# Later steps of preparation inside the scan: other ticks, other buffers, VectorE's part cut in pieces

## What was changed

`SA` and `RH` become rings of 24 chunk slots: chunk `pos` of pair `p` sits in slot `(9p + pos) % 24`. The steps prepared in the scan move to ticks 3, 6, 8, 11, 14 and 17. VectorE's part of a step ahead of its masks is split into five functions, which are issued at two or three ticks (`decays_summed`, `decays_centred`, `keys_by_rates`, `keys_by_decays`, `between_middles`); ScalarE's exponents are issued among its stage work. The mask of the key products and these products themselves move ahead of the last duo's stage of their tick. The two turns of a pair's inverses are issued apart for pairs 1 and 3. The blocks of pairs 2 and 3 are turned in ticks 9 and 18. Room for the rings comes from a key buffer of two slots in place of three, one half of `DGM`, and from `RR`, `RE` and one constant, which are laid over buffers that are free or, for `bd`, no longer loaded; `WO` lies in other places.

```diff
+RINGED = 8 * STEP
...
+ringed = lambda p, pos: (p * NU + pos) % RINGED
...
-        m["KR"] = sb("KR", [P, 3, 2, SC])
+        m["KR"] = sb("KR", [P, 2, 2, SC])
...
-        m["SA"], m["RH"] = sb("SA", [P, 2, NU, 2, CH]), sb("RH", [P, 2, NU, 4 * HD])
+        m["SA"], m["RH"] = sb("SA", [P, RINGED, 2, CH]), sb("RH", [P, RINGED, 4 * HD])
...
-        m["RR"], m["PRD"] = sb("RR", [P, 3, 2, CH]), g["PRD"]
+        q_and_k0 = [g["Q"].rearrange("p j n -> p (j n)")[:, u * 2 * CH:(u + 1) * 2 * CH] for u in range(2)] + [g["K0"][:, T - 2 * CH:T]]
+        m["RR"], m["PRD"] = [a.rearrange("p (z n) -> p z n", z=2) for a in q_and_k0], g["PRD"]
...
-        m["WO"] = rows(pair(m["SA"], 0), 2) + rows(pair(m["RH"], 0), 2) + rows(flat(m["KR"]), 2) + rows(pair(TOK, 1), 1) + rows(flat(KAL), 1)
+        of_tok = lambda u: TOK[:, u].rearrange("p c a n -> p (c a n)")
+        in_sa, in_rh = rows(flat(m["SA"][:, :, :, :]), 6), rows(m["RH"][:, :, :].rearrange("p c n -> p (c n)"), 6)
+        m["WO"] = in_sa[3:6] + in_rh[3:6] + rows(flat(m["KR"]), 1) + rows(flat(KAL), 1)
...
     def load(self, sp, i):
         p, c0, k = i // NSTEP, (i % NSTEP) * SC, i - self.first
-        if k >= 3:
-            sp.wait_ge(self.d_ki, k - 2)
-            sp.wait_ge(self.d_al, k - 2)
-        sp.dma_start(self.m["KR"][:, i % 3], self.keys[p, :, :, c0:c0 + SC]).then_inc(self.s_kr[i % 3], 16)
+        if k >= 2:
+            sp.wait_ge(self.d_ki, k - 1)
+            sp.wait_ge(self.d_al, k - 1)
+        sp.dma_start(self.m["KR"][:, i % 2], self.keys[p, :, :, c0:c0 + SC]).then_inc(self.s_kr[i % 2], 16)
 
     def loaded(self, eng, i):
-        eng.wait_ge(self.s_kr[i % 3], 16 * ((i - self.first) // 3 + 1))
+        eng.wait_ge(self.s_kr[i % 2], 16 * ((i - self.first) // 2 + 1))
...
     def decays(self, dve, i):
+        self.decays_summed(dve, i)
+        self.decays_centred(dve, i)
+
+    def decays_summed(self, dve, i):
         m, k = self.m, i - self.first
-        chunks = lambda a: a.rearrange("p (c n) -> p c n", c=STEP)
-        TW, FF, MU = m["TW"][:, :], m["FF"][:, :], m["MU"][:, i % 2]
+        TW, FF = m["TW"][:, :], m["FF"][:, :]
         dve.wait_ge(self.a_tanh, k + 1)
         dve.tensor_scalar(TW, TW, 1.0, -0.5 * DECAY, ALU.add, ALU.mult).then_inc(self.d_chain, 1)
         dve.wait_ge(self.d_chain, 4 * k + 1)
         dve.tensor_tensor_scan(FF, m["START"][:, :], TW, 0.0, ALU.mult, ALU.add).then_inc(self.d_chain, 1)
...
+    def decays_centred(self, dve, i):
+        m, k = self.m, i - self.first
+        chunks = lambda a: a.rearrange("p (c n) -> p c n", c=STEP)
+        TW, FF, MU = m["TW"][:, :], m["FF"][:, :], m["MU"][:, i % 2]
         dve.wait_ge(self.d_chain, 4 * k + 2)
         if k >= 2:
...
     def scaled_keys(self, dve, i):
-        g, m, p, pos, u, k = self.g, self.m, i // NSTEP, (i % NSTEP) * STEP, i % 2, i - self.first
-        own = i % NSTEP == NSTEP - 1
-        KR = m["KR"][:, i % 3]
+        self.keys_by_rates(dve, i)
+        self.keys_by_decays(dve, i)
+        self.between_middles(dve, i)
+
+    def keys_by_rates(self, dve, i):
+        m, u, k = self.m, i % 2, i - self.first
+        KR = m["KR"][:, i % 2]
...
+
+    def keys_by_decays(self, dve, i):
+        g, m, p, u, k = self.g, self.m, i // NSTEP, i % 2, i - self.first
+        own = i % NSTEP == NSTEP - 1
         dve.wait_ge(self.d_ak, k + 1)
...
+    def between_middles(self, dve, i):
+        g, m, p, pos, k = self.g, self.m, i // NSTEP, (i % NSTEP) * STEP, i - self.first
+        own = i % NSTEP == NSTEP - 1
         dve.wait_ge(self.a_emu, k + 1)
...
-            last = dve.tensor_tensor(m["SA"][:, p % 2, pos:pos + STEP, h, :], self.g["PS"][:, 2 + h, 0:SC].rearrange("p (c n) -> p c n", c=STEP),
+            last = dve.tensor_tensor(m["SA"][:, ringed(p, pos):ringed(p, pos) + STEP, h, :], self.g["PS"][:, 2 + h, 0:SC].rearrange("p (c n) -> p c n", c=STEP),
...
-        act.activation(m["RH"][:, p % 2, pos:pos + 2].rearrange("p c n -> p (c n)"), g["PS"][:, 2, :], ACT.Copy)
-        act.activation(m["RH"][:, p % 2, pos + 2], g["PS"][:, 3, 0:4 * HD], ACT.Copy).then_inc(self.a_rh, 1)
+        at = ringed(p, pos)
+        act.activation(m["RH"][:, at:at + 2].rearrange("p c n -> p (c n)"), g["PS"][:, 2, :], ACT.Copy)
+        act.activation(m["RH"][:, at + 2], g["PS"][:, 3, 0:4 * HD], ACT.Copy).then_inc(self.a_rh, 1)
...
     def inverses_turned(self, dve, p):
+        self.inverse_turned(dve, p, 0)
+        self.inverse_turned(dve, p, 1)
+
+    def inverse_turned(self, dve, p, k):
         m = self.m
         dve.wait_ge(self.g_inv, p - self.subs_from + 1)
-        for k, src in ((0, m["XS"][:, :, :].rearrange("p i c -> p c i")), (1, m["XS"][:, :, :])):
-            last = dve.transpose(m["INV"][:, p % 2, k].rearrange("p g n -> p n g"), src)
-        last.then_inc(self.d_inv, 1)
+        src = m["XS"][:, :, :] if k else m["XS"][:, :, :].rearrange("p i c -> p c i")
+        dve.transpose(m["INV"][:, p % 2, k].rearrange("p g n -> p n g"), src).then_inc(self.d_inv, 1)
...
-STEPS_AT = {6: 6, 8: 7, 12: 8, 16: 9, 18: 10, 22: 11}
-FIRST_STEP, FIRST_RATES_AT = 6, 4
+STEPS_AT = {3: 6, 6: 7, 8: 8, 11: 9, 14: 10, 17: 11}
+FIRST_STEP, FIRST_RATES_AT = 6, 0
+CENTRED_AT = {1: 6, 4: 7, 7: 8, 9: 9, 12: 10, 15: 11}
+BY_DECAYS_AT = {2: 6, 5: 7, 10: 9, 13: 10, 16: 11}
+TURNED_AFTER = {7: ((1, 0),), 17: ((2, 0), (2, 1)), 28: ((3, 0),)}
+TURNED_BEFORE = {9: ((1, 1),), 29: ((3, 1),)}
+BLOCKS_TURNED_AT = {9: 2, 18: 3}
...
             def _(act):
+                def exponents(i):
+                    if i // NSTEP >= 3 and i % NSTEP == NSTEP - 1:
+                        act.wait_ge(d_re, i // NSTEP - 2)
+                    R.exps(act, i)
                 for t in range(TIMES):
                     i = STEPS_AT.get(t)
                     if t == FIRST_RATES_AT:
                         R.tanhs(act, FIRST_STEP)
-                    if t == FIRST_RATES_AT + 1:
-                        R.exps(act, FIRST_STEP)
                     if i is not None:
                         if i + 1 < PAIRS * NSTEP:
                             R.tanhs(act, i + 1)
                         R.blocks(act, i)
-                    for d, stage in at(t):
+                    for at_once, (d, stage) in enumerate(at(t)):
+                        if at_once == min(1, len(at(t)) - 1) and t in CENTRED_AT:
+                            exponents(CENTRED_AT[t])
...
                     if i is not None:
-                        if i + 1 < PAIRS * NSTEP:
-                            if (i + 1) // NSTEP >= 3 and (i + 1) % NSTEP == NSTEP - 1:
-                                act.wait_ge(d_re, (i + 1) // NSTEP - 2)
-                            R.exps(act, i + 1)
                         if own_step(t) is None:
...
             def _(dve):
+                def turned(p, k):
+                    if p >= 2 and k == 0:
+                        d = (p - 1) * NDUO - 1
+                        dve.wait_ge(p_u[d % RING], d // RING + 1)
+                    R.inverse_turned(dve, p, k)
                 for t in range(TIMES):
                     i = STEPS_AT.get(t)
-                    if t == FIRST_RATES_AT:
-                        R.decays(dve, FIRST_STEP)
-                    if t == FIRST_RATES_AT + 1:
-                        R.scaled_keys(dve, FIRST_STEP)
+                    for p, k in TURNED_BEFORE.get(t, ()):
+                        turned(p, k)
+                    if t in CENTRED_AT:
+                        R.decays_centred(dve, CENTRED_AT[t])
+                    if t in BY_DECAYS_AT:
+                        R.keys_by_decays(dve, BY_DECAYS_AT[t])
                     if i is not None:
                         R.alpha_masked(dve, i)
-                    for d, stage in at(t):
+                    for at_once, (d, stage) in enumerate(at(t)):
+                        if at_once == len(at(t)) - 1 and i is not None:
+                            R.keys_masked(dve, i)
                         u, k, n, p = d % RING, d // RING, len(chunks_of(d)) * 4 * HD, d // NDUO
                         if 1 <= stage <= 3:
                             dve.wait_ge(p_w[u], 3 * k + stage)
-                            rh = RH[:, p % 2, chunks_of(d)[0]:chunks_of(d)[-1] + 1].rearrange("p c n -> p (c n)")
+                            rh = RH[:, ringed(p, chunks_of(d)[0]):ringed(p, chunks_of(d)[-1]) + 1].rearrange("p c n -> p (c n)")
...
-                                last = dve.tensor_tensor(RE[r], m["RR"][r, p % 3], mapped_r, ALU.add)
+                                last = dve.tensor_tensor(RE[r], m["RR"][p % 3][r], mapped_r, ALU.add)
                             last.then_inc(d_re, 1)
-                    if i is not None:
-                        R.keys_masked(dve, i)
-                        if i % NSTEP == NSTEP - 1:
-                            R.own_masked(dve, i)
+                    if i is not None and i % NSTEP == NSTEP - 1:
+                        R.own_masked(dve, i)
...
+                    if t == FIRST_RATES_AT:
```

(76 more changed lines are left out.)

## The program it belongs to

```python
h = rms_norm(x) * (1 + scale(c)) + shift(c)              # 1024 tokens x 1024
q, k, v, g_att, rwkv_in, g_rwkv = split(h @ W_in)
y_att = softmax(q @ k.T / 8) @ v                          # 8 query heads, 2 key heads of 64
# rwkv_in passes a 3-tap filter over time and gives r, k, v and two ranks of 64 (wd, ad)
w = exp(-DECAY * sigmoid(w0 + tanh(wd) @ w_up));  a = sigmoid(a0 + ad @ a_up)
kk = unit(k * k_k);  kt = k * (1 + (a - 1) * k_a);  akk = a * kk
for t in range(1024):                                     # one scan forward, one backward, 8 heads
    S = S * w[t] - outer(S @ kk[t], akk[t]) + outer(v[t], kt[t])
    y[t] = S @ r[t]
y_rwkv = group_norm(y_fwd + y_bwd) + bonus
x = x + gate(c) * rms_norm(concat(y_att * silu(g_att), y_rwkv * silu(g_rwkv)) @ W_out)
```

## The kernel as it stood

| | |
|---|---|
| time, median of 3 runs | 617.1 us (616.33 to 620.24) |
| the profiled execution, span of the slowest core | 618.6 us |
| spans of the 8 cores | 609.8 to 618.6 us |
| busy, TensorE / VectorE / ScalarE / GpSimd | 501.4 / 349.8 / 211.4 / 215.2 us |
| the scan in the profile | about 355 to 592 us |

### Its profile

The page is one execution under the profiler, slowest core; times in us unless marked ns, Lnnn a source line. Parts: engine busy times, 40 slices in busy tenths (PEclk is TensorE's granted clock), DMA queues, the critical chain, the costliest instruction groups (busy, mean ns, idle before and its releaser), DMA issues. The chain is left out here.

```text
span 618.6 us, 10399 instructions; the slowest of 8 cores (609.8 to 618.6 us)
## 1 busy us (share of the span) xinstructions
PE 501.4 (81%) x4266; PEld 400.6 (65%) x4266; DVE 349.8 (57%) x597; ACT 211.4 (34%) x452; POOL 215.2 (35%) x294
## 2 busy tenths in 40 slices
PE   5756999999999996788779497869688699069985
PEld 3304999999999974555446375658576588058842
DVE  0476527394761475866686728774567663034456
ACT  4306662423333143564035124432344132002220
POOL 0020354555440100002893089600498228810000
PEclk9955999999999998898669668878798699659999
DMA  8994313433614663010000020100000000004230
GB/s 248 339 339 171 103 41 101 141 112 101 179 57 137 202 210 109 25 33 20 0 1 2 0 77 27 28 27 1 1 2 2 1 3 2 1 1 163 112 137 34
DMA packets 15120, 50.85 MB, mean 82 GB/s; under 512 B 1504, under 2 KB 4960, under 8 KB 14048
## 3 DMA queue, kind: packets, MB, share of 16 engines
q1 hardware_dynamic: 15072, 50.18, 25.4%
HBM read 44.41 MB, written 5.77 MB: 81 GB/s over the span
## 5 line engine op out<-in xcount | busy, mean ns | idle before, releaser
L660 PE MATMUL PS<-HH,SPLIT 128*128 128x390 f32 x528 | 104.1, 330 | 4.8 <-DVE HL L538 4.2
L660 PEld LDWEIGHTS PS<-HH,SPLIT 128*128 128x128 f32 x528 | 87.3, 192 | 7.4 <-issue 6.5
L1046 POOL TENSOR_TENSOR XS<-XS,TMP 128x31 f32<-128x31 f32 (+15 forms) x124 | 73.2, 590 | 9.7
L1044 POOL TENSOR_TENSOR TMP<-NT,XS 128x31 f32<-128x31 f32 (+15 forms) x124 | 68.2, 550 | 9.7
L1394 DVE TENSOR_TENSOR PLACE<-PS,RH 128x512 f32<-128x512 f32 (+1 forms) x60 | 37.3, 635 | 51.1 <-PE PS L1464 51.1
L279 POOL TENSOR_TENSOR SPLIT<-WR,SPLIT 128x1024 fp32r<-128x1024 f32 x11 | 27.5, 2503 | 108.7 <-ACT SPLIT L332 108.7
L660 PE MATMUL PS<-HL,SPLIT 128*128 128x390 f32 (+1 forms) x264 | 57.6, 327 | 0.0
L1464 PE MATMUL PS<-PLACE 128*128 128x128 f32 x288 | 49.1, 319 | 3.9 <-DVE PLACE L1394 3.9
L1039 POOL MEMSET XS<- 128x1024 f32 x4 | 3.8, 951 | 136.8 <-DVE NT L1022 113.4
L556 DVE SCALAR_TENSOR_TENSOR X<-PS,PRM,X 128x128 f32<-128x128 f32 x72 | 19.4, 344 | 51.6 <-ACT X L361 51.6
L1464 PEld LDWEIGHTS PS<-PLACE 128*128 128x128 f32 x288 | 40.8, 217 | 10.5 <-DVE PLACE L1394 5.1
(11 more groups left out here) (253 smaller groups left out, 1011.4 us busy)
## 6 DMA issues: line engine op xcount, KB each, us to landing
WR<-in_w_slots SPq DMA_DIRECT2D x27, 512.0 KB, 4.8
LEFT<-in_w_ada SPq DMA_DIRECT2D x8, 1024.0 KB, 21.1
keys<-X SPq DMA_DIRECT2D x8, 576.0 KB, 5.1
KR<-keys SPq DMA_DIRECT2D x12, 384.0 KB, 3.6
X<-in_xt SPq DMA_DIRECT2D x8, 520.0 KB, 9.7
RSTD<-in_w_ada SPq DMA_DIRECT2D x4, 512.0 KB, 4.0
LEFT<-in_w_ada SPq DMA_DIRECT2D x4, 512.0 KB, 4.5
CS<-in_consts SPq DMA_DIRECT2D x2, 512.0 KB, 23.1
```

Source lines behind the costliest of these rows:

```text
L660: m = pe.matmul(PS[:, slot_banks(n) + b, 0:hi - lo], w[:, n % 2, k, :], h[:, k, lo:hi], start=(k == 0 and term == 0), stop=(k == KD - 1 an ...
L1044: link(pool.tensor_tensor(t, NT[:, j + 1:32, j].unsqueeze(2).broadcast_to((P, low, left)), XS[:, j, 0:left].unsqueeze(1).broadcast_to((P, ...
L1046: step = pool.tensor_tensor(XS[:, j + 1:32, 0:left], XS[:, j + 1:32, 0:left], t, ALU.add)
```

## Forecast, written ahead of the run

The scan's pace was taken to be set by the chain of a pair's inverses and VectorE's uncut preparation. Sum: 617 - 16 (wait) - 11 (idle pieces) - 1 (clock) = 589 us, 8 times in 10 between 576 and 602.

## Measured

The edit saved 5.0% of the run time.

The changed kernel took 587.5 us (median of 4 runs, 586.5 to 589.8) against 617.0 us for the kernel before on the same chip: the ratio is 0.950, with a 95% interval from 0.9466 to 0.9534. The prediction was 589 us. The medians differ by 29.5 us; the ratio, which leaves out the longest of the four runs, in which the cores of one die ran at a lower granted clock than the others, makes it 31.

What follows compares the result with a forecast made beforehand.

Steps and rivals of the forecast that it cites:

- The wait for the last inverses: Late in the scan TensorE waits for the last pair's inverses; 16 of the 21 us hole (525.9 to 547.0) taken as gone.
- The step that failed: GpSimd needs about 38 us for the last inverses, ticks 19 to 28 give it 33; 5 us of waiting left.
- The price of a tick: In the scan, ticks free of preparation take some 3.3 us, an estimate from ticks 30 to 39.
- The smaller pieces: From 352 to 490 us TensorE is idle for 32 us; 11 taken back, the rest stays.
- The clock: The granted clock, 0.68 around the hole in TensorE's work, should give back a microsecond.
- The way to the other side: Six steps in ticks 3 to 17 crowd VectorE, stretch these ticks by more than 20 us; end at about 620 us.

## Review

### Why the total was right and its terms were not all

The main cause of the gain is the faster pace of the ticks in which the scan also prepares, and the new order of instructions gives it, once the earlier ticks have taken GpSimd's inverses out of its way. Ahead of the wait for the last inverses the scan took 145.3 us after and 166.6 before (medians of the cores), 21 us less. Put in one after the other, the new ticks gave 2.4 us of these, the early key products and masks with the split turns 5.4, and the pieces of VectorE's and ScalarE's part 13.5. With the last pair's substitution cut in both kernels the change was still worth 21 of its 31 us (ratios to the kernel before 0.9364 and 0.9708). The shorter wait gave the other 9 or 10.

- **The wait for the last inverses, said to lose 16 of 21 us, lost 9.** The mechanism was right: the blocks of the last pair are turned at tick 18 and not 22, and TensorE waits less for the inverses. The size was off. The step that failed put GpSimd's 38 us against 33 us of other work and took 5 us of waiting as left. In the changed kernel GpSimd's 38.5 us are followed by 3.7 us in which VectorE turns the inverses, which the sum left out, and the ticks against them ran at a granted clock of 1.00 and were over in 30.3 us (469.0 to 499.3). 38.5 + 3.7 - 30.3 is 11.9, the wait that the trace shows. The price of a tick, 3.3 us, was read from ticks 30 to 39 of the kernel before, which by the first additions of ticks 30 and 40 took 35.6 us and not 33; ticks 19 to 28 of the changed kernel took 3.0 each.
- **The smaller pieces, said to give back 11 us of TensorE's idle time, gave about 12.** With the new ticks but VectorE's and ScalarE's part of a step in one piece the kernel took 602.4 us, and TensorE was idle for 27.2 us ahead of the last wait against 14.9. TensorE's waits for VectorE's additions fell from 18.2 us before (20.0 with the part in one piece) to 5.2, on core 1. The operations stayed the same, as predicted: VectorE was busy for 353.8 us and 349.8 before. The gain came from where they stand between the additions. The other parts of the change took away 2 to 3 us of idle time more (29.8 before, 27.2 with the part in one piece), for which the prediction had no term.
- **The clock, said to give a microsecond, gave about five.** It was looked for around the wait alone. TensorE's busy time in the scan, for the same matmuls, fell from 181.8 to 176.4 us on the median core, and from 186.2 to 176.5 on core 1, the slowest of the kernel before. On core 1 the granted clock in ticks 10 to 19 was 0.85 before, where TensorE stood idle for 16 of 74 us, and 1.00 after, with 5 of 52 us idle. The Trainium skill, in "TensorE: Matmul & The Clock Gate", Part 1, says that the throttled clock is the default and that activity releases it; the trace agrees, with 0.61 while TensorE stood still for 20 us and 1.00 where it was busy for 28.2 of 28.2 us. Closing gaps and faster matmuls did not go in step, though: most of the five microseconds were there already with VectorE's part in one piece (177.6 us busy), and the pieces, which closed 12 us of gaps, made the matmuls faster by one. Which of the early key products, the masks and the split turns gave the others was not tried.
- **The sum held because errors cancelled.** 7 us too much for the wait, and some 9 too little for the pace ahead of it (12 said for pieces and clock together, 21 measured), which made 589 of 587.5. That the total fits is luck to this extent: the range would have been left had the two erred the same way.
- **Ticks and order were treated as two terms to be added, and they are not.** The new ticks with the old order gave 14 us (605.1 us, ratio 0.9768). The new order at the old ticks gave 7 (612.4 us, 0.9886). Both together give 31. At the old ticks the faster order reaches tick 20 before the inverses of pair 2 are there; TensorE waited 8.5 us for them, and wait and turn for pair 3 rose from 21.3 to 23.8 us. With nine rows of pair 2's substitution and most of pair 3's left out, the same order took 586.8 us, and 152.3 us ahead of the last wait in place of 158.0. So at the old ticks, with GpSimd's chain out of the way, the order is worth 14 of the 21 us (152.3 against 166.4 in the kernel before with the last substitution cut), and the other 7 need the new ticks.
- **The way to the other side did not come.** Six steps in ticks 3 to 17 were said to be able to crowd VectorE. Ticks 0 to 9 did grow, by 6 us (58.6 to 65.0 us on core 1): they now hold more of the preparation, and the early turn of pair 1's inverses in tick 7 left TensorE standing for 4.0 us in one piece. Ticks 10 to 19 lost 22 us. VectorE is busy for 43.8 of 52.0 us there, so there was room, but not much.

What stays open: of the 7 us by which the changed kernel's pace beats the new order at the old ticks (145.1 against 152.3 us, inverses cut in both), how much is the even spacing of the steps, how much is GpSimd's company at other ticks, and how much is the turn in tick 7, before which VectorE waited 4.6 us at the old ticks and 1.3 at the new.

### What to carry to other kernels

When a long chain on a side engine and the pace of the main work meet at one point, a gain in pace moves into the wait for the chain: price both together, with the tick's price of the kernel after, and count every link of the chain, the last turn too. A block of work on an engine that others wait for briefly and often is cheaper in pieces between its short duties, though no operation is saved (13.5 us here). Where a granted clock below 1 stands beside idle gaps, look for faster matmuls too when the gaps close; here they were 5 us beside 25 us of idle time, and not in proportion to the gaps that each part closed. Read such a term on several cores: the slowest core alone showed twice the gain of the median one.

### What the runs showed of the hardware

- VectorE and GpSimd slow each other, both ways. VectorE's product of two SBUF operands of 128x384 took 0.56 us alone (at 407.8 us of the kernel before) and 1.03 beside GpSimd (at 465.4 us); an addition of a PSUM and an SBUF operand, 128x512, took 0.69 in both. With nine rows of pair 2's substitution left out, VectorE was busy 2.7 us less in ticks 10 to 19 (47.6 to 44.9) for as many instructions. GpSimd's substitution took 38.5 us with VectorE mostly on PSUM operands (469.0 to 507.6 in the changed kernel), and 43.0 us for pair 2 beside the preparation (418.4 to 461.4, by the idle time of 7.66 us before its next start at 469.0). The Trainium skill, in "SBUF — State Buffer", section "SBUF: two separate sides", has one port pair that VectorE with two SBUF inputs and GpSimd hold in turns, each for a whole instruction; by that rule both would lose time and the additions none, and the trace agrees.
- A wait cost its own length and a little behind it. With the last pair's substitution cut, wait and turn of the kernel before shrank by 17.7 us (21.3 to 3.6), the stretch ahead of it stayed (166.6 and 166.4), and the rest of the scan behind it shrank by 2.3 (46.4 to 44.1), where the granted clock rose from 0.91 to 0.98. In the changed kernel the same cut took 8.3 us of wait (12.0 to 3.7) and 1.4 behind it. The kernels' times fell by 18 us (15 to 21 by the interval) and by some 8, which is too rough to show the small part by itself.
